# RWKV-hybrid decoder step: decode reads placed inside the chunk chains, twelve spreads per layer made by VectorE

### Which function is being tuned?

```python
# DeltaNet, per chunk (64 rows of the prompt, or the 4 rows of one decode sequence)
u = u0_n - jnp.einsum('bhcd,bhde->bhce', kcd_n, s)
o = jnp.einsum('bhcd,bhde->bhce', qd_n, s) + jnp.einsum('bhij,bhje->bhie', qk_n, u)
s = s * gl_n[..., None, None] + jnp.einsum('bhcd,bhce->bhde', kd_n, u)
# RWKV-7, per row (the kernel computes it in chunks as well)
sa = jnp.einsum('bhvk,bhk->bhv', s, a_t)
s = s * w_t[:, :, None, :] + sa[..., None] * b_t[:, :, None, :] + v_t[..., None] * k_t[:, :, None, :]
y_t = jnp.einsum('bhvk,bhk->bhv', s, r_t)
```

### Which lines change?

The decode reads are split in two halves of four sequences, issued in the chunk chains; for RWKV other work between the chunks is reordered to make room. The filler matmuls there go, save two in DeltaNet's first gap. ScalarE copies each half. VectorE takes over the twelve spreads of RWKV's decode state in each layer, and its RWKV deviations move ahead of RetNet's state and normalization.

```diff
@@ -435,7 +435,7 @@
         U_ok = sig("u_ready", 8)
         Os_ok = sig("sample_o_ready", 2)
         S_ok = sig("state_ready", 8)
-        USO_ok = sig("sample_state_read", 2)
+        USO_ok = sig("sample_state_read", 4)
         spread_seq = ctx.enter_context(nc.semaphore("spread_steps"))
         UX_ok = sig("spread_ready", 6)
         SS_ok = sig("sample_state_updated", 2)
@@ -928,8 +928,8 @@
                     freed(pe, l, y, "U0", t)
                 if c:
                     before_u()
-                    if not y:
-                        beats(pe, (0, 2, 4, 4)[c])
+                    if not y and c == 1:
+                        beats(pe, 2)
                     wait(pe, U_ok, l, y * 4 + c - 1)
                 b, full = fill(pe, l, y, "S", c)
                 for x, h, odd, p in heads():
@@ -946,25 +946,29 @@
                     i = mm(pe, out, U[t][rows, h, :], products(y, t, 0, x, 0)[rows, :], start=not y)
                 i.then_inc(full, 1)
 
-            def sample_chunks(l, y, beside=lambda: None):
-                freed(pe, l, y, "W", 4)
-                wait(pe, ss_in, l, y)
-                b, full = fill(pe, l, y, "SU")
-                for q in range(NB):
-                    cols = slice(SEQ + DS * q, SEQ + DS * (q + 1))
+            def sample_reads(l, y, part):
+                if part == 0:
+                    freed(pe, l, y, "W", 4)
+                    wait(pe, ss_in, l, y)
+                b, full = fill(pe, l, y, "SU", part)
+                for q in range(NB // 2):
+                    seq = NB // 2 * part + q
+                    cols = slice(SEQ + DS * seq, SEQ + DS * (seq + 1))
                     for x, h, odd, p in heads():
                         s = half(h)[0]
                         both = Q[s, p, 0:4:3, cols] if y else Q[s, p, 2:4, cols]
-                        out = b[s, p * 64:(p + 1) * 64].rearrange("p (a b) -> p a b", a=2)[:, :, DS * q:DS * (q + 1)]
-                        i = mm(pe, out, SS[s, p, q, :], both)
+                        out = b[s, p * 32:(p + 1) * 32].rearrange("p (a b) -> p a b", a=2)[:, :, DS * q:DS * (q + 1)]
+                        i = mm(pe, out, SS[s, p, seq, :], both)
                 i.then_inc(full, 1)
-                beside()
-                wait(pe, USO_ok, l, y)
+
+            def sample_turned(l, y):
+                wait(pe, USO_ok, l, 2 * y + 1)
                 b, full = fill(pe, l, y, "SUT")
                 for p in range(3):
                     i = tr(pe, b[0:32, p * P:(p + 1) * P], USO[:, p, 1, :])
                 i.then_inc(full, 1)
-                beats(pe, 3 - y)
+
+            def sample_outputs(l, y):
                 wait(pe, U_ok, l, y * 4 + 3)
                 b, full = fill(pe, l, y, "O", 4)
                 for x, h, odd, p in heads():
@@ -1347,13 +1351,14 @@
                 rw_naturals(l, 0)
                 chunk_inputs(l, 0, 2)
                 chunk_reads(l, 0, 2)
-                chunk_outputs(l, 0, 2)
+                chunk_outputs(l, 0, 2, lambda: sample_reads(l, 0, 0))
                 rw_products(l, 1)
                 chunk_reads(l, 0, 3)
-                chunk_outputs(l, 0, 3)
+                chunk_outputs(l, 0, 3, lambda: sample_reads(l, 0, 1))
+                sample_turned(l, 0)
                 rw_naturals(l, 1)
                 rw_decays(l, 2)
-                sample_chunks(l, 0)
+                sample_outputs(l, 0)
                 rw_products(l, 2)
                 for t in range(3):
                     first_level(l, 1, t)
@@ -1367,29 +1372,25 @@
                 chunk_inputs(l, 1, 1)
                 rt_sample_weights(l)
 
-                def outputs_and_cross():
-                    rt_outputs(l)
+                def states_and_cross():
+                    rt_prompt_state(l)
                     rt_crossed(l)
 
                 chunk_outputs(l, 1, 0)
                 chunk_reads(l, 1, 1)
-                chunk_outputs(l, 1, 1, lambda: rt_prompt_state(l))
+                chunk_outputs(l, 1, 1, states_and_cross)
                 chunk_inputs(l, 1, 2)
                 chunk_reads(l, 1, 2)
-                chunk_outputs(l, 1, 2, outputs_and_cross)
+                chunk_outputs(l, 1, 2, lambda: rt_outputs(l))
+                sample_reads(l, 1, 0)
                 chunk_reads(l, 1, 3)
-
-                def rt_means():
-                    wait(pe, rtO_ok, l, 1)
-                    means(l, RT_KS)
-
-                chunk_outputs(l, 1, 3, rt_means)
-
-                def rt_rest():
-                    rt_sample_state(l)
-                    variances(l, 1, RT_KS)
-
-                sample_chunks(l, 1, rt_rest)
+                chunk_outputs(l, 1, 3, lambda: sample_reads(l, 1, 1))
+                sample_turned(l, 1)
+                wait(pe, rtO_ok, l, 1)
+                means(l, RT_KS)
+                sample_outputs(l, 1)
+                rt_sample_state(l)
+                variances(l, 1, RT_KS)
                 outputs_of_group(pe, l, 1)
                 wait(pe, Os_ok, l, 1)
                 means(l, RW_K)
@@ -1667,13 +1668,16 @@
                     o = OT[:, 3 * y:3 * y + 3, CHUNK * c:CHUNK * (c + 1)]
                     tt(o, o, b[:, 0:3 * CHUNK].rearrange("p (a b) -> p a b", a=3), ADD).then_inc(free, 1)
 
-            def sample_chunks(l, y):
+            def sample_turned(l, y):
                 flat = lambda a: a[0:32, :, :].rearrange("p a b -> p (a b)")
                 b, free = take(dve, l, y, "SUT")
                 freed(dve, l, y, "U0", 2)
                 tt(flat(U[2]), flat(U[2]), b[0:32, 0:384], SUB).then_inc(U_ok.sem, 1)
                 wait(dve, U_ok, l, y * 4 + 3)
                 V.engine_nop().then_inc(free, 1)
+
+            def sample_outputs(l, y):
+                wait(dve, USO_ok, l, 2 * y + 1)
                 b, free = take(dve, l, y, "O", 4)
                 tt(OT[:, 3 * y:3 * y + 3, SEQ:], b[:, 0:96].rearrange("p (a b) -> p a b", a=3), USO[:, :, 0, :], ADD)\
                     .then_inc(Os_ok.sem, 1)
@@ -1691,6 +1695,19 @@
                 if p == 2:
                     freed(dve, l, y, "SS", 2)
                     V.engine_nop().then_inc(SS_ok.sem, 1)
+
+            def rw_spreads(l, p):
+                if p == 0:
+                    wait(dve, natb_ok, l, 2)
+                    filled(dve, l, "rtss")
+                if p == 2:
+                    filled(dve, l, 1, "SS", 0)
+                rows = [(0, U[2][0:32, 2 * p, :]), (1, U[2][0:32, 2 * p + 1, :]),
+                        (2, nat[2][0:32, 2, 2 * p, :]), (3, nat[2][0:32, 2, 2 * p + 1, :])]
+                for k, src in rows:
+                    own(spread(V, spread_at(1, p, k), src))
+                settle()
+                V.engine_nop().then_inc(UX_ok.sem, 1)
 
             def rw_squares(l):
                 own(V.tensor_scalar(omka, par(l, "ka", 0, 3), -1.0, 1.0, MUL, ADD))
@@ -2245,12 +2263,16 @@
                 rt_summed(l)
                 chunk_reads(l, 1, 3)
                 chunk_outputs(l, 1, 3)
+                sample_turned(l, 1)
                 deviations(l, RT_KS)
+                sample_outputs(l, 1)
+                rw_deviations(l)
                 rt_state(l)
-                sample_chunks(l, 1)
+                for p in range(2):
+                    rw_spreads(l, p)
                 rt_normed(l)
-                rw_deviations(l)
                 rw_normed(l)
+                rw_spreads(l, 2)
                 residual(l)
                 norm_outputs(l)
                 if l == 0:
@@ -2438,10 +2460,11 @@
                 copy(OT[:, 3 * y:3 * y + 3, CHUNK * c:CHUNK * (c + 1)], b[:, 0:3 * CHUNK].rearrange("p (a b) -> p a b", a=3))\
                     .then_inc(free, 1)
 
-            def sample_chunks(l, y):
-                b, free = take(act, l, y, "SU")
-                copy(USO[:, :, :, :].rearrange("p a b c -> p (a b c)"), b[:, 0:192]).then_inc(USO_ok.sem, 1)
-                wait(act, USO_ok, l, y)
+            def sample_reads(l, y, part):
+                b, free = take(act, l, y, "SU", part)
+                cols = slice(16 * part, 16 * part + 16)
+                copy(USO[:, :, :, cols], b[:, 0:96].rearrange("p (a b c) -> p a b c", a=3, b=2)).then_inc(USO_ok.sem, 1)
+                wait(act, USO_ok, l, 2 * y + part)
                 nc.scalar.nop().then_inc(free, 1)
 
             def rw_prepare(l):
@@ -2581,11 +2604,12 @@
                 prompt_chunk(l, 0, 1)
                 rw_tile(l, 0)
                 chunk_inputs(l, 0, 2)
+                sample_reads(l, 0, 0)
                 prompt_chunk(l, 0, 2)
+                sample_reads(l, 0, 1)
                 prompt_chunk(l, 0, 3)
                 rw_tile(l, 1)
                 rw_decays(l, 2)
-                sample_chunks(l, 0)
                 inverses(l, 1)
                 head_roots(l, range(3), GROUP_EPS)
                 rw_tile(l, 2)
@@ -2594,12 +2618,13 @@
                 chunk_inputs(l, 1, 1)
                 prompt_chunk(l, 1, 0)
                 rt_prompt_state(l)
```

(12 more changed lines are left out.)

### Where does the old version spend its time?

One profiled execution on the slowest core, in us unless ns is written; L12 is line 12 of the kernel. 1 busy time (PEld: TensorE's weight loads), 2 busy tenths in 40 slices (PEclk: granted clock), 3 DMA queues, 4 the chain that ended last, 5 costly groups with the idle time before them and its releaser, 6 DMA issues.

```text
span 1855.1 us, 38918 instructions
## 1 busy us (share of the span) xinstructions
PE 1817.0 (98%) x17940; PEld 995.0 (54%) x17940; DVE 469.1 (25%) x1039; ACT 249.0 (13%) x570; POOL 91.5 (5%) x118
## 2 busy tenths in 40 slices
PE   8999999999999999999999999999999999999997
PEld 6778875766666777888563333333333333333332
DVE  2436655100001252664540001001000100100031
ACT  2342222000001144221300000000000000000001
POOL 0000014000000000011300000000000000000000
PEclk9999999999999999987989999999999999999999
DMA  7330023633321332002399999999999999999992
GB/s 246 103 106 3 3 67 102 267 136 136 137 102 42 125 102 73 4 5 65 116 356 387 411 408 416 401 418 415 407 419 407 412 403 423 417 406 418 410 415 93
DMA packets 66664, 453.64 MB, mean 245 GB/s; under 512 B 10208, under 2 KB 37152, under 8 KB 42048
## 3 DMA queue, kind: packets, MB, share of 16 engines
q1 hardware_dynamic: 60704, 431.43, 58.1%
q0 software_dynamic: 5376, 19.49, 2.8%
q10 hardware_dynamic: 416, 0.16, 0.0%
HBM read 441.47 MB, written 9.60 MB: 243 GB/s over the span
## 4 chain that ended last, share of the span: by engine, by line
PE 94%; DVE 5%; ACT 1%; issue 1%; DMA 0%; DVEq 0%
PE bank L544 92%; PE bank L558 2%; DVE ring L1425 1%; DVE work L1425 1%; DVE hT L1425 1%; DVE work L1428 0%; DVE X L1425 0%; DVE hT L1828 0%; DMA X<-x_in_dram 0%; DVE AV L1760 0%; ACT work L2391 0%; ACT L2280 0%; DVE work L2169 0%; ACT work L2539 0%; ACT stat L2280 0%
## 5 line engine op out<-in xcount | busy, mean ns | idle before, releaser
L544 PE MATMUL bank<-ring,hT 128*32 128x512 f32 (+2 forms) x6336 | 625.2, 538 | 0.0
L544 PEld LDWEIGHTS bank<-ring,hT 128*32 128x32 f32 (+1 forms) x6336 | 223.9, 112 | 399.6 <-issue 387.7
L544 PE MATMUL bank<-hT,ring 128*128 128x288 f32 x1632 | 405.7, 409 | 1.1 <-DVEq L1478 1.0
L544 PE MATMUL bank<-ring,work 128*32 128x512 f32 (+4 forms) x3168 | 390.8, 569 | 0.0
L544 PEld LDWEIGHTS bank<-hT,ring 128*128 128x128 f32 x1632 | 310.0, 191 | 97.5 <-issue 13.8
L1425 DVE TENSOR_TENSOR work<-work,bank 128x384 f32<-128x384 f32 (+2 forms) x142 | 77.8, 560 | 764.7 <-ACT work L2512 502.0
L544 PEld LDWEIGHTS bank<-ring,work 128*32 128x32 f32 (+3 forms) x3168 | 129.9, 116 | 238.0 <-issue 234.9
L2512 ACT ACTIVATE work<-bank 128x512 f32<-128x512 f32 (+1 forms) x48 | 26.1, 544 | 549.2 <-PE bank L544 549.2
L544 PE MATMUL bank<-ring 64*64 64x64 f32 (+11 forms) x1152 | 72.1, 278 | 3.3 <-DVE SS L1425 2.7
L2276 ACT ACTIVATE ring<-bank 128x32 f32<-128x32 f32 (+7 forms) x144 | 41.3, 335 | 186.9 <-PE bank L544 161.2
L2120 DVE COPY hT<-bank 128x512 f32<-128x512 f32 x8 | 5.5, 692 | 226.4 <-PE bank L544 226.4
(11 more groups left out here) (257 smaller groups left out, 1053.5 us busy)
## 6 DMA issues: line engine op xcount, KB each, us to landing
ring<-moe_dram SPq DMA_DIRECT2D x168, 2048.0 KB, 11.2
ring<-ffn_dram SPq DMA_DIRECT2D x22, 1536.0 KB, 12.7
ring<-w_in_dram SPq DMA_DIRECT2D x18, 1536.0 KB, 6.7
ring<-w_out_dram SPq DMA_DIRECT2D x2, 1536.0 KB, 6.9
work<-w_out_dram SPq DMA_DIRECT2D x2, 1280.0 KB, 7.2
ring<-w_out_dram SPq DMA_DIRECT2D x2, 1280.0 KB, 10.1
ring<-w_in_dram SPq DMA_DIRECT2D x2, 1152.0 KB, 5.2
C<-consts_dram SPq DMA_DIRECT2D x1, 1912.5 KB, 15.8
```

Of the source, the lines that this page charges most:

```text
L544: return nc.tensor.matmul(out, lhsT, rhs, start=start, stop=stop, skip_group_check=True)
```

### What were the times without the change?

| what | us |
|---|---|
| time, median of 3 (range) | 1854.48 (1851.49 to 1863.14) |
| the profiled execution's own time | 1856.85 |
| its span in the profile | 1855.1 |
| TensorE matmul busy | 1817.0 (98%) |
| VectorE busy | 469.1 (25%) |
| ScalarE busy | 249.0 (13%) |
| GpSimd busy | 91.5 (5%) |
| mean granted TensorE clock | 0.98 |

### What was predicted before the run?

The prediction took short hand-offs between TensorE, VectorE and ScalarE as the bound, TensorE's issue order being only one limit. It added 1.4 us (DeltaNet) and 0.6 us (RWKV) in each of two layers, 4 us: 1858.5 us, range 1846 to 1871.

### What happened to the run time?

The kernel needs nearly the same time, 0.48% more.

| | median, us | range | ratio to before (95% interval) |
|---|---|---|---|
| before (10 executions) | 1855.05 | 1851.49 to 1863.14 | |
| changed kernel (10 executions) | 1865.56 | 1859.19 to 1869.87 | 1.0048 (1.0033 to 1.0064) |

The kernel is slower by half a per cent, about 9 us by the ratio and 10.5 us by the medians. The profiled execution took 1863.85 us, with a span of 1862.0 us and a mean granted clock of 0.975. On the page of the changed kernel the engines' busy time moved as the change says (VectorE 10 us up, GpSimd 27 us down), and TensorE is busy for 97% of the span (98% before).

The account below looks back on a forecast made before the run.

Parts of the forecast that it names:

- RWKV's stage: RWKV chunks through residual sums: earlier squares gain about 3 us, spreads on VectorE cost more; net plus 0.6 us a layer.
- The term of the spreads: Twelve spreads on VectorE cost 7.6 us: 5.0 before RetNet's output, 2.5 between RWKV output and residual sums, some hidden in idle time.
- RWKV's earlier squares: Squares ready sooner on VectorE, where TensorE idled 1.69 us before the variances: a gain of about 3 us.
- The last four spreads: Spreads on VectorE between the RWKV output and the residual sums: an estimated cost of 2.5 us.
- The price of one spread: Estimated at 0.63 us on VectorE, from three 128x512 products that took 1.89 us there.
- DeltaNet's reads: Half the reads (1.85 us) in each of two chunk gaps; their old block was off the path: plus 1.4 us a layer.
- The rival in the prediction: Reads on the path in both stages, up to 3.7 us each in two layers: about 1840 us; faster by over 1%: 0.04.
- The clock: Granted at 0.50 near the chunk chains; fewer fillers and more TensorE idling may stretch that phase, a shorter one pays; widens range.

### Why was the prediction right in direction and wrong in its parts?

The forecast was 1858.5 us, slower by 4 us and within 1%, with a range of 1846 to 1871; 1865.56 us was measured, slower by half a per cent. The direction, the range and the class held, partly by luck: the sum of 4 us held two errors of opposite sign, a cost of the spreads that was far too small and a gain in RWKV's stage that was missing.

**The main cause** is the place of the eight spreads. They run for 4.96 us on VectorE ahead of RetNet's normalization, and TensorE, whose next products need RetNet's output, stood still for 3.96 us in the first layer and 3.95 us in the second. With the same spreads on the same engine placed one call later the kernel took 1845.41 us instead of 1865.56, and the stretch from RWKV's decode update to the square sum of the last residual sum went from 54.97 and 55.15 us to 48.21 and 48.20 us.

**The term of the spreads** was mis-sized. The prediction set 5.0 us of spreads ahead of RetNet's output against 3 us from RWKV's earlier squares and against idle time of VectorE, and with 2.5 us for the last four spreads it kept 0.6 us a layer. Measured by the move of one call, the eight spreads cost 6.8 and 7.0 us. The faulty step is setting one against the other. TensorE needs RWKV's squares and then RetNet's output, and both stand in one queue on VectorE. The squares did come in time: TensorE had waited 1.39 and 1.69 us for them before the change and did not wait for them after it, so that part was worth about half of the 3 us. But they came in time by standing ahead of RetNet's product with its gate, as the spreads do. Before the change this product began 4.4 us ahead of RWKV's variances on TensorE; with the squares moved and the spreads one call later it began 0.3 us behind their start, and TensorE did not wait; with the spreads ahead of it as well it began 5.4 us behind, and TensorE ran dry. The two edits did not cancel on RetNet's product, they added up. The last four spreads, given 2.5 us, cost about 0.5 us: from the start of the matmuls on the first spread pair to the last square sum it took 30.75 us before and 31.30 us after (first layer).

The price of one spread was right. The estimate was 0.63 us from VectorE's 128x512 products; four of them took 2.48 us, 0.62 each, against 4.03 us or more for four on GpSimd. The Trainium skill, "Trainium Architecture — The Big Picture", "The five engines, in one table", calls GpSimd twice as slow as VectorE for streaming elementwise work; here the factor is 1.6, and the kernel got slower by moving to the quicker engine, because the slower one had nobody waiting.

**DeltaNet's reads** were forecast at +1.4 us a layer: they would lengthen the chunk chain and free nothing, since their block lay beside VectorE's wait for ScalarE's exponentials. The second half of that is right: with DeltaNet's reads put back into their block, and the spreads on GpSimd in both cases, the kernel took 1849.74 us against 1849.43 us. The size holds only on average. In the first layer, at full clock, they cost 0.4 us, because half of the reads (1.49 us) ran in the time in which TensorE has to await VectorE's update of U anyway: 0.7 us was forecast for that gap and nothing came. In the second layer the profiled execution lost 5.6 us there, with the clock at 0.50 from 800 to 810 us. In the profiles of all kernels, six layers with the block took 19.95 to 20.11 us for this stage, and six with the reads in the chain 20.34 to 25.69 us, 1.7 us more in the mean. Whether the moved reads and the missing filler matmuls bring on the low clock, or one profile of each kernel happened to catch it, is open.

**RWKV's stage** had no term for reads that leave the path; the prediction said only that the squares come earlier. It is what the change gains. With everything of the change but the spreads the kernel took 1849.43 us, 6 us less than before, and as much (1849.74 us) with only RWKV's half of the move. From RWKV's first state to the last square sum, at granted clocks of 0.83 to 0.86, it took 81.08 us before (second layer) and 74.64 to 75.57 us in three layers of those two kernels; the changed kernel, with the wait in it, took 79.62 and 79.67 us at 0.85. How much of the gain is the reads, and how much the new order of RetNet's work, the missing fillers or the earlier squares, no run shows. The rival in the prediction, that the reads are on the path and the kernel gets down to about 1840 us, was thus half right at most: not in DeltaNet's stage, and likely in RWKV's. The gain was there in the changed kernel, and the spreads took more than it away.

**The clock** was named as what widens the range, and it did. The executions of the changed kernel had a mean clock of 0.974 in the median, those of the kernel before 0.980. Within each kernel, time follows that number by 12 to 19 us for 0.01. The executions that had 0.979 to 0.981 took 1859.2 us (changed, a single one), 1855.6 us (before, a single one), 1862.1 to 1864.4 us (the kernel before with the spreads moved to VectorE and nothing else) and 1848.98 to 1851.60 us (the changed kernel with the spreads left on GpSimd). A line through each kernel's own executions gives at 0.980: 1856.2 us before, 1857.6 changed, 1863.2 with the spreads alone moved, 1849.5 with the spreads left on GpSimd, 1851.1 with DeltaNet's reads in their block besides, and 1849.5 with the eight spreads one call later. By these lines, an estimate, the spreads ahead of RetNet's output cost 7 to 8 us at equal clock, and the rest of the 11 to 20 us that the medians give comes with a lower clock. The whole change costs 1.4 us at equal clock (the changed kernel's own executions reach only 0.979); most of the 10.5 us between the medians goes with 0.974 instead of 0.980. The place of the spreads goes along with that clock: moved one call later, nothing else changed, the median clock is 0.9815 against 0.974, over ten executions each. That TensorE's wait is the means is likely, with the clock at 0.65 right behind it, but no kernel had the wait without the spreads.

### What carries over to other kernels?

Moving work from a slow idle engine to a quick one that others wait for is priced by who waits for the next item in the quick engine's queue, not by its share of busy time (25% here). Before putting work into an in-order queue, look for a place where that engine waits for a third one, as VectorE does for ScalarE's roots here: the same 5 us cost nothing that could be measured there, and 7 us a layer one call earlier. Two items in one queue ahead of a third do not cancel because one of them was worth bringing forward: the third is late by both. And two bundled edits can hide each other: all but the spreads was a gain of 6 us in a change that lost 9.

### What did the runs show of the hardware?

TensorE's granted clock fell without a long wait of the engine. In the first layer of the changed kernel it was 1.00 from 258 to 264 us, 0.72 from 264 to 266 us and 0.50 from 266 to 282 us, with TensorE busy for at least 1.83 of every 2 us from 262 to 268 us and all the time from there to 282 us (ends of matmuls are modelled). Where it falls differs from one kernel to the next and between the two layers of one execution. The RWKV stretch took 18.10 us in both layers of the kernel with the eight spreads one call later, at a mean clock of 0.91, and 24.65 and 24.52 us in the changed kernel at 0.62, with the same matmuls on TensorE.

VectorE and GpSimd slowed each other. VectorE's product over 128x576 elements took 1.48 us while GpSimd made spreads and 0.76 us without them, also where the DMA engines were fully busy beside it (share 1.06, the kernel with the eight spreads one call later). Four spreads on GpSimd took 4.03 us where VectorE was nearly idle, and 5.66 us beside its RetNet normalization (both in the changed kernel with the spreads left on GpSimd).

Over ten executions of the kernel with the eight spreads one call later the time ran from 1835.51 to 1860.41 us while the mean clock ran from 0.988 to 0.975. A single profile can thus be off by more than the effect looked for. Marks between fixed instructions were steadier, but only within one order of work and at like clock: the tail was 48.18 and 48.19 us in the two layers of the kernel before (clock 0.99 and 1.00), 48.21 and 48.20 us with those spreads later (1.00), and 52.85 and 48.82 us with the spreads left on GpSimd (0.91 and 1.00). That the first two pairs are alike says nothing, since they do not hold the same work.
